# Shared attention buffers filled a stage early, and group ends issued some turns later, in a hybrid decoder layer

### What is the reference?

```python
h = rms_norm(x, norm_w) * (1 + scale) + shift
q_sb, k_sb, v_sb, g_sb, c_q, c_kv, k_rope, g_mla = split(h @ w_in)
# stick-breaking attention, head width 64, strictly causal
z = (q_sb @ k_sb.T) / 8
log_keep = where(strict, log_sigmoid(-z), 0)
after = cumsum(log_keep, reverse=True) - log_keep
o_sb = (where(strict, exp(log_sigmoid(z) + after), 0) @ v_sb) * silu(g_sb)
# latent attention, head width 96 for q and k, 64 for v, causal softmax
q = rope(rms_norm(rms_norm(c_q) @ w_uq));  k, v = from(rms_norm(c_kv) @ w_ukv, k_rope)
o_mla = (softmax(causal(q @ k.T / sqrt(96))) @ v) * silu(g_mla)
out = x + gate * (concat(o_sb, o_mla) @ w_out)
```

### What does the change do?

The key, query and value buffers of the two attentions become one set. `attend_sb` first loads only keys and the last group's queries of its first head, part of them from ScalarE's queue, and during its last pair of heads it loads high keys, queries and values of `attend_mla`'s first head. The output weights get buffers of their own and are loaded during `attend_mla`'s last pair. The high and low copies of a group's end move by two turns in `attend_sb`, by three in `attend_mla`, where the quotient moves by one. The token stage has blank lines added and no instruction changed.

```diff
-        buf = {x: [m.sb(f"{x}{i}", [P, S], F32R) for i in range(2)] for x in ("kk", "qh", "ql")}
-        v = [m.sb(f"v{i}", [P, NB, P], F32R) for i in range(2)]
+        buf = {"kk": shared.kh, "qh": shared.qh, "ql": shared.ql}
+        v = shared.v
...
-            for hp in range(2):
-                load_qk(0, hp)
+            late = slice((GROUPS - 1) * GW, S)
+            for at in range(2):
+                sp.dma_start(buf["kk"][0][at * HD:(at + 1) * HD, :].bitcast(F32), qk[at, H * HD:H * HD + HD, :]
+                             ).then_inc(s_first, 16)
+            for dst, l in (("qh", 0), ("ql", 1)):
+                for at in range(2):
+                    sp.dma_start(buf[dst][0][at * HD:(at + 1) * HD, 0:late.start].bitcast(F32), qk[l, 0:HD, 0:late.start]
+                                 ).then_inc(s_qk[0], 16)
+
+            sp.sem_inc(s_qk[0], 32)
             load_v(0, 0)
+            load_qk(0, 1)
...
                 if not last:
-                    sp.wait_ge(s_z, it * U + U // 2)
-                    sp.sem_inc(s_step, 1)
                     load_qk(it + 1, 0)
...
+                else:
+
+                    for dst, which, l, sem in ((shared.qh, 0, 0, shared.s_qkh), (shared.kh, 1, 0, shared.s_qkh),
+                                               (shared.ql, 0, 1, shared.s_qkl)):
+                        sp.dma_start(dst[0][0:QK, :].rearrange("p (n c) -> p n c", n=NB).bitcast(F32),
+                                     qkM[which, l, :, :, 0:P].rearrange("n p c -> p n c")).then_inc(sem, 16)
...
+                else:
+                    sp.dma_start(v[0][:].bitcast(F32), vM[:, :, 0:P].rearrange("n p c -> p n c")).then_inc(shared.s_v, 16)
...
+            late = slice((GROUPS - 1) * GW, S)
+            for dst, l in (("qh", 0), ("ql", 1)):
+                for at in range(2):
+                    act.dma_start(buf[dst][0][at * HD:(at + 1) * HD, late].bitcast(F32), qk[l, 0:HD, late]
+                                  ).then_inc(s_first, 16)
...
-                for body, after in ((half_sum, AFTER), (high, AFTER + 1)):
+                for body, after in ((half_sum, AFTER), (high, AFTER + 3)):
...
-                for body, after in ((finish, AFTER), (low, AFTER + 2)):
+                for body, after in ((finish, AFTER), (low, AFTER + 4)):
...
-                  gate=LAG, quotient=LAG + 2, mh=LAG + 2, ml=LAG + 3)
-    TAIL = LAG + 3
+                  gate=LAG, quotient=LAG + 3, mh=LAG + 5, ml=LAG + 6)
+    TAIL = LAG + 6
...
-            load_qk(0, 0)
-            load_v(0, 0)
+
+            sp.dma_start(kl[0][0:QK, :].rearrange("p (n c) -> p n c", n=NB).bitcast(F32),
+                         qkS[1, 1, :, :, 0:P].rearrange("n p c -> p n c")).then_inc(s_qkl[0], 16)
...
+                if last:
+                    for k in range(KD):
+                        sp.dma_start(wout.w[k][:], t["w_out"][0, k * P:(k + 1) * P, :]).then_inc(wout.s_w, 16)
...
-            for k in range(KD):
-                sp.dma_start(w[k][:], t["w_out"][0, k * P:(k + 1) * P, :]).then_inc(s_w[k], 16)
-                if k in (1, 3):
-                    load(k // 2, k // 2)
+            for b in range(2):
+                load(b, b)
...
+            act.wait_ge(wout.s_w, 16 * KD)
             for k in range(KD):
-                act.wait_ge(s_w[k], 16)
                 nc.scalar.activation(wh[:, k, :], w[k][:], ACT.Copy).then_inc(s_wh, 1)
```

More of the change, by code:

```diff
@@ L47 @@
 Tables = namedtuple('Tables', 'cc ss')
+Shared = namedtuple('Shared', 'kh qh ql v s_qkh s_qkl s_v')
+OutWeights = namedtuple('OutWeights', 'w s_w')
 class Stage:
@@ L1298, in turns_through, with attend_sb @@
         return self.groups[group]["turns"] if group >= 0 else self.groups[group + self.G]["turns"] - self.T
-def attend_sb(nc, t, qk, vS, gates, mix):
+def attend_sb(nc, t, qk, vS, gates, mix, shared, qkM, vM):
     plan = Plan()
@@ L1343, in attend_sb @@
         s_qk = [m.sem(f"qk{i}") for i in range(2)]
+        s_first = m.sem("first")
         s_v = [m.sem(f"v{i}") for i in range(2)]
@@ L1419, in body @@
                 load_v(it, 1)
+                sp.wait_ge(s_z, it * U + U // 2)
+                sp.sem_inc(s_step, 1)
                 if not last:
-                    sp.wait_ge(s_z, it * U + U // 2)
-                    sp.sem_inc(s_step, 1)
                     load_qk(it + 1, 0)
-                    sp.wait_ge(s_pv, it * T + T // 2)
-                    sp.sem_inc(s_step, 1)
+                else:
[3 more added lines that the diff above has]
+                                     qkM[which, l, :, :, 0:P].rearrange("n p c -> p n c")).then_inc(sem, 16)
+                sp.wait_ge(s_pv, it * T + T // 2)
+                sp.sem_inc(s_step, 1)
+                if not last:
                     load_v(it + 1, 0)
+                else:
+                    sp.dma_start(v[0][:].bitcast(F32), vM[:, :, 0:P].rearrange("n p c -> p n c")).then_inc(shared.s_v, 16)
                 for g in (3, 2):
@@ L1541, in _ @@
             slot(PAIRS, plan.rest)
-            for x in range(AFTER + 2):
+            for x in range(AFTER + 5):
                 group_ends(PAIRS, x)
@@ L1634, in unit @@
                 hp, i = u["head"], u["g"] * QG + u["r"]
-                if n in (0, U // 2):
+                if n == 0 and isinstance(it, int):
+                    pe.wait_ge(s_first, 96)
+                elif n in (0, plan.groups[0]["units"] if isinstance(it, int) else 0, U // 2):
                     pe.wait_ge(s_qk[hp], it * 96 + 96)
@@ L1753, in at, with attend_mla @@
         return found
-def attend_mla(nc, t, qkS, vS, gates, mix):
+def attend_mla(nc, t, qkS, vS, gates, mix, shared, wout):
     plan = Turns()
@@ L1783, in attend_mla @@
         maskr = [m.sb(f"maskr{i}", [P, P], F32R) for i in range(2)]
-        kh, kl, qh, ql = ([m.sb(f"{x}{i}", [P, S], F32R) for i in range(2)] for x in ("kh", "kl", "qh", "ql"))
-        v = [m.sb(f"v{i}", [P, NB, P], F32R) for i in range(2)]
+        kh, qh, ql, v = shared.kh, shared.qh, shared.ql, shared.v
+        kl = [m.sb(f"kl{i}", [P, S], F32R) for i in range(2)]
         w = [m.sb(f"w{i}", [P, GW]) for i in range(RING)]
@@ L1807, in attend_mla @@
         s_rows = m.sem("rows")
-        s_qkh = [m.sem(f"qkh{i}") for i in range(2)]
-        s_qkl = [m.sem(f"qkl{i}") for i in range(2)]
-        s_v = [m.sem(f"v{i}") for i in range(2)]
+        s_qkh = [shared.s_qkh, m.sem("qkh1")]
+        s_qkl = [shared.s_qkl, m.sem("qkl1")]
+        s_v = [shared.s_v, m.sem("v1")]
         s_gate = m.sem("gate")
@@ L2169, in _, with output @@
             run(pe, dict(piece=piece, pm=to_row, turn=scores, product=product, spread=spread, sum=over_keys))
-def output(nc, t, keep, mix_sb, mix_mla, out):
+def output(nc, t, keep, mix_sb, mix_mla, out, wout):
     with ExitStack() as ctx:
@@ L2177, in output @@
         s_step = m.sem("step")
-        w = [m.sb(f"w{i}", [P, D]) for i in range(KD)]
+        w = wout.w
         wh = m.sb("wh", [P, KD, D], F32R)
@@ L2185, in output @@
         po = [m.ps(f"po{i}", [P, D]) for i in range(2)]
-        s_w = [m.sem(f"w{i}") for i in range(KD)]
         s_wh = m.sem("wh")
@@ L2319, in build @@
         early.close()
[L2320 to L2323, removed]
+        sems = [nc.alloc_semaphore(x) for x in ("first_qkh", "first_qkl", "first_v", "w_out")]
+        with ExitStack() as both:
+            shared = Shared(*([both.enter_context(nc.sbuf_tensor(f"{x}{i}", [P, S], F32R)) for i in range(2)]
+                              for x in ("keys", "q_hi", "q_lo")),
+                            [both.enter_context(nc.sbuf_tensor(f"values{i}", [P, NB, P], F32R)) for i in range(2)],
+                            *sems[0:3])
+            attend_sb(nc, t, qk_sb.rearrange("l n p s -> l (n p) s"), v_sb, gates[0:4], mix_sb, shared, qk_mla, v_mla)
+            wout = OutWeights([ctx.enter_context(nc.sbuf_tensor(f"w_out{k}", [P, D], F32, side="right"))
+                               for k in range(KD)], sems[3])
+            attend_mla(nc, t, qk_mla, v_mla, gates[4:8], mix_mla, shared, wout)
+        output(nc, t, keep, mix_sb, mix_mla, out, wout)
+        nc.clear_and_free_semaphores([s_slab, s_hs, *sems])
         nc.all_engine_barrier()
```

### What did one profiled run look like?

One profiled execution on the slowest core, in us unless ns is written; L12 is line 12 of the kernel. 1 busy time (PEld: TensorE's weight loads), 2 busy tenths in 40 slices (PEclk: granted clock), 3 DMA queues, 4 the chain that ended last, 5 costly groups with the idle time before them and its releaser, 6 DMA issues. The chain is left out here.

```text
span 2163.4 us, 32782 instructions
## 1 busy us (share of the span) xinstructions
PE 1924.4 (89%) x9697; PEld 1571.3 (73%) x9697; DVE 1239.1 (57%) x1862; ACT 953.3 (44%) x1894; POOL 1011.9 (47%) x1035
## 2 busy tenths in 40 slices
PE   6389999997999997598989889499999999985998
PEld 1258888886999996377777777278787887874886
DVE  1731111114555555598989888378787888872111
ACT  1521111114333333377767667367676775762000
POOL 0400000000333333199889889567777776781122
PEclk9689999998999998699999999789899998997999
DMA  8326563445455554732517150453342534105664
GB/s 293 106 78 185 155 180 107 136 151 186 163 195 185 187 179 136 180 72 62 142 36 180 32 125 0 110 115 79 78 107 51 117 78 86 52 20 194 194 183 147
DMA packets 225371, 273.69 MB, mean 127 GB/s; under 512 B 13776, under 2 KB 161520, under 8 KB 219616
## 3 DMA queue, kind: packets, MB, share of 16 engines
q1 hardware_dynamic: 219936, 259.76, 42.4%
q10 hardware_dynamic: 5312, 12.58, 1.8%
HBM read 159.06 MB, written 109.05 MB: 124 GB/s over the span
## 5 line engine op out<-in xcount | busy, mean ns | idle before, releaser
L1944 POOL TENSOR_TENSOR mla_wl<-mla_w,mla_wh 128x512 fp32r<-128x512 f32 (+1 forms) x320 | 374.6, 1184 | 158.5 <-ACT mla_wh L1980 150.6
L1465 POOL TENSOR_TENSOR sb_wl<-sb_wf,sb_wh 128x512 fp32r<-128x512 f32 (+2 forms) x240 | 285.5, 1190 | 19.2
L1563 DVE TENSOR_TENSOR_SCAN sb_w<-sb_kp,sb_w,sb_beside 128x512 f32<-128x512 f32 x192 | 245.4, 1278 | 36.9 <-ACT sb_kp L1486 20.6
L1979 ACT ACTIVATE mla_w<-mla_zt 128x512 f32<-128x512 f32 (+1 forms) x320 | 170.6, 533 | 126.8 <-PE mla_zt L2133 62.9
L568 PE MATMUL pt_po<-h_hi,pt_wh 128*128 128x512 f32 x512 | 200.3, 391 | 9.4 <-DVE pt_wl L499 9.4
L569 PE MATMUL pt_po<-h_lo,pt_wh 128*128 128x512 f32 x512 | 199.9, 390 | 0.0
L570 PE MATMUL pt_po<-h_hi,pt_wl 128*128 128x512 f32 x512 | 199.9, 390 | 0.0
L2021 DVE TENSOR_REDUCE mla_nmx<-mla_zn 128x1 f32<-128x512 f32 (+2 forms) x320 | 191.8, 601 | 11.2 <-PE mla_zn L2100 7.3
L1486 ACT ACTIVATE sb_kp<-sb_z 128x512 f32<-128x512 f32 (+3 forms) x320 | 168.4, 530 | 33.7 <-PE sb_z L1646 16.1
L1643 PE MATMUL sb_z<-sb_kk,sb_qh 128*128 128x512 f32 (+3 forms) x320 | 132.8, 415 | 54.8 <-ACT sb_kp L1486 30.3
L1463 POOL CAST sb_wh<-sb_wf 128x512 fp32r<-128x512 f32 (+2 forms) x240 | 142.1, 592 | 72.3 <-ACT sb_wf L1497 61.8
(11 more groups left out here) (229 smaller groups left out, 4384.5 us busy)
## 6 DMA issues: line engine op xcount, KB each, us to landing
mod_wada<-in_w_ada SPq DMA_DIRECT2D x6, 2048.0 KB, 8.4
qk_mla<-tk_th SPq DMA_DIRECT2D x64, 192.0 KB, 2.1
qk_mla<-tk_tl SPq DMA_DIRECT2D x64, 192.0 KB, 2.3
mod_x<-in_x ACTq DMA_DIRECT2D x16, 512.0 KB, 4.2
pt_w<-in_w_feat SPq DMA_DIRECT2D x16, 512.0 KB, 6.0
hT<-h_hi SPq DMA_DIRECT2D x16, 512.0 KB, 3.6
hT<-h_lo SPq DMA_DIRECT2D x16, 512.0 KB, 5.2
qk_sb<-pt_oh SPq DMA_DIRECT2D x32, 256.0 KB, 2.5
```

Source lines behind the costliest of these rows:

```text
L1465: nc.gpsimd.tensor_tensor(wl[i][:, lo:GW], wf[i][:, lo:GW], wh[i][:, lo:GW].bitcast(F32), ALU.subtract).then_inc(s_plo, 1)
L1563: nc.vector.tensor_tensor_scan(kept, keeps, beside[:, 0:b - a], 1.0 if u["n"] == 0 else w[u["g"]][:, u["r"], b:b + 1], ALU.mult, ALU.bypas ...
L1944: nc.gpsimd.tensor_tensor(wl[i][:, cols], w[i][:, cols], wh[i][:, cols].bitcast(F32), ALU.subtract).then_inc(s_lo, 1)
L1979: nc.scalar.activation(w[i][:, cols], zt[x % 2][:, cols], ACT.Exp).then_inc(s_w, 1)
```

### How long did it take before?

| | |
|---|---|
| median of 3 runs | 2162.2 us (2160.57 to 2168.74) |
| time of the profiled execution | 2165.11 us, span 2163.4 us |
| TensorE (PE) busy | 1924.4 us, 89% |
| TensorE weight loads (PEld) | 1571.3 us, 73% |
| VectorE (DVE) busy | 1239.1 us, 57% |
| GpSimd (POOL) busy | 1011.9 us, 47% |
| ScalarE (ACT) busy | 953.3 us, 44% |
| mean granted clock of TensorE | 0.933 |

### Did it help?

The kernel now needs 2.8% less time.

The kernel after takes 2100.0 us in the median (2098.4 to 2106.6) against 2161.4 us before (2158.2 to 2168.7): a ratio of 0.9717, 95% interval 0.9685 to 0.975. That is 61 us less, outside the range of the prediction on the fast side.

What follows compares the result with a forecast made beforehand. TensorE, busy for 1924.4 us, was taken to set the end; its waits were to shrink by 8 + 6.5 + 9 + 15 + 7 = 45.5 us, 41 after some came back: 2121 us, 2102 to 2142 in 8 cases of 10.

Steps and rivals of the forecast that it cites:

- the term for these ends: Softmax stage's group ends: issuing the copies later removes most of TensorE's 10.2 us of waits for ScalarE's exponentials, 7 us.
- The way to slower: Both attentions: filling gaps lowers granted clock from about 0.93 to 0.89, costing some 43 us, near 2183 us; slower: 0.04.
- Group ends of the stick-breaking stage: Issuing the copies later there removes half of TensorE's 30.3 us of waits for ScalarE's kept fractions, 15 us.
- Start of the stick-breaking stage: TensorE's 22.1 us wait on the low queries' load: 1.5 MB come first, on two queues, about 8 us less.
- Start of the softmax stage: TensorE's 17.9 us wait on keys shrinks only until the stage's masks are ready, 6.5 us less.
- Output stage: Weight loads leave it, the first mix load still follows the last store: 9 us off 16.8 and 5.1 us.
- The other four terms of the forecast: Stick-breaking start 8 us, softmax start 6.5, output stage 9, stick-breaking group ends 15.

### Why was the prediction wrong in its size?

The direction was right, and so was the mechanism as far as it went: the measured gain is 61 us, the forecast one was 41 us, and the kernel ended 2 us below the range of 2102 to 2142 us.

**The main cause of the outcome** is the end of the groups in the softmax stage. Before, ScalarE waited there for a product of VectorE, 16 times for 25.9 us in all; behind it TensorE stood still for a microsecond or two, and then, at eleven of the sixteen ends, its granted clock dropped to 1.2 GHz for 3 to 7 us. Moving the copies by three turns (and the quotient by one) took away nearly all of these waits and every such drop inside the stage. With that move alone the kernel took 2127.2 us against 2163.0 us, 36 us less, and inside the stage the mean clock went from 0.94 to 1.00.

**The step that failed** is the term for these ends: 7 us, taken as most of TensorE's 10.2 us of waits for the exponentials. It counted the standing still and left out what followed it. With the move alone the stage shrank by 37.7 us: 12.2 us less standing still, and 25.5 us less busy time for the same matmuls. That the busy time is the clock's was shown by leaving the ends where they were and putting zero-adding matmuls in front of the stall: ScalarE still waited 25.3 us, TensorE's standing still in the stage fell by less (26.4 to 16.8 us) than the 15 us of added work, and yet the clock was 1.00 and the kernel 19 us faster.

The number could have been had from the trace before. The lower level is half of the full clock, so inside the stage a clock of 0.94 over 509 us means 2 x 0.06 x 509 = 61 us at the lower level; by this estimate half of that, 30 us, is what a stage without those stretches can win, and 26 us were measured. The Trainium skill, page "TensorE: Matmul & The Clock Gate", counts so in its section "Terms": low-clock time times the share of the clock that is missing; the trace agrees, 30 us against 26. In its section "HAM oscillation — how this bites in real kernels" the Trainium skill tells of waits for transfers that bring the clock down at every tile; here waits on ScalarE and VectorE of 1.34 and 1.10 us did the same.

**The way to slower** that the prediction named, a clock that falls when the gaps are filled, had the wrong sign: filling the gaps raised the clock, from 0.92 to 0.97 over the softmax stage and from 0.96 to 0.98 over the stick-breaking one.

**Group ends of the stick-breaking stage:** 15 us were forecast, half of TensorE's 30.3 us of waits for the kept fractions; with that move alone the stage lost 12.9 us. The size came out near, but in part by luck: the wait fell by 18 us and 10 us came back as a new wait for VectorE's low parts, which leaves 8 us, and 6.4 of the 12.9 us were busy time of TensorE at a higher clock, the same part that the forecast left out.

**Start of the stick-breaking stage:** 8 us were forecast, the wait fell by 2.2 us (22.1 to 19.9). The prediction took it that 1.5 MB "come first". They do not: the second queue's quarter of the queries runs beside all that the first queue holds. Transfers of the kernel after in these 20 us (what, KB each, median us from issue to landing):

```profile
q_hi<-qk_sb SPq DMA_DIRECT2D x2, 384.0 KB, 10.3
q_lo<-qk_sb SPq DMA_DIRECT2D x2, 384.0 KB, 12.8
...
q_hi<-qk_sb ACTq DMA_DIRECT2D x2, 128.0 KB, 6.1
q_lo<-qk_sb ACTq DMA_DIRECT2D x2, 128.0 KB, 11.3
```

Of the 128 KB pieces, the two of the high queries landed after 6.1 us, but the two of the low queries, on which the first matmul waited, after 11.3 us, about as late as 384 KB pieces that it does not need. From the first issue to that matmul, 870.0 to 884.7 us, the first queue moved 2.46 MB and the second 0.52 MB. The Trainium skill, page "DMA: Bandwidth & Descriptors", section "Queues, rings and completion order", says that a DMA engine takes turns between the queues that have work for it; the trace agrees in that both queues moved data side by side. Issuing the late queries ahead of everything else on one queue was not tried.

**Start of the softmax stage:** 6.5 us were forecast. The wait fell by 5.7 us (18.0 to 12.2), up to the masks as argued, but 3 us came back right behind it, as waits for the first maxima (2.2 us before, 5.2 after). The timeline of VectorE in the kernel after:

```profile
1376.88 1.22 DVE L2122 CAST mla_kl<-mla_zeros 1x2048 fp32r<-1x2048 f32 x1 [7.86 <-POOL mla_maskf L1973]
...
1380.31 1.22 DVE L2122 CAST q_lo<-mla_zeros 1x2048 fp32r<-1x2048 f32 x1
1381.56 1.29 DVE L2060 TENSOR_REDUCE mla_nmx<-mla_zn 128x1 f32<-128x512 f32 x2
```

VectorE fills four rows with zeros, from 1376.9 to 1381.5 us, before it reaches the first maximum, and TensorE waits 3.4 us for that maximum. Before, this work was hidden behind the loads.

**Output stage:** 9 us were forecast out of the 16.8 us wait at its start and 5.1 us of waits for weight remainders; 0.6 us of the wait and 6.9 us of the stage were measured. The waits for the remainders, in the kernel before

```profile
PE out_po L2278 <- DVE out_wl L2250: 5.1, 2, 4.4
```

are gone after. Of the 6.9 us, 4.3 us are less standing still, and 2.6 us are busy time of TensorE, whose clock in this stage went from 0.96 to 0.98. The weight loads were out of the way, but the first mix load still waited for the last store and the barrier. Beside the early loads, that wait was 14.4 us with the group ends at their old turns and 16.2 us with them moved; with the loads as before, 16.8 us, and 17.8 us with the softmax ends moved alone. Both pairs of traces point to the moved copies, of which the last two now come behind the last matmul, but this was not tested by itself.

The terms as measured, from the two traces: 2.2 and 2.7 us at the two attention starts (5.7 less the 3 that came back), 7.5 us at the output, 13.0 us and 37.9 us in the two attentions (the softmax stage's 34.9 and the 3 that its start took back), and 1.9 us ahead of it all, where nothing was changed. That makes 65.2 us of span; the medians differ by 61.4 us. The other four terms of the forecast were too large by some 13 us together, which hid part of the 31 us that the softmax ends were short.

### What carries over to other kernels?

Before a stall of TensorE is priced by its length, look at the granted clock behind it: here 26 us of standing still in one stage, 10 of them waits for ScalarE, went with 61 us at half clock, which cost 26 us more. The price is in the trace of the kernel before, as granted clock below one inside a stage that is otherwise busy. When an in-order engine feeds TensorE, an instruction that waits for a third engine is better issued when its input is long there; and where such a wait can't be moved, a little harmless work for TensorE in front of it can pay more than it costs, as 15 us of added matmuls did here (19 us gained).

### What was not expected of the hardware?

Short waits were enough: behind 1.34 and 1.10 us of standing still, with five matmuls between the two, the granted clock was at 0.52 and 0.62 in the next two stretches of 4 us. With zero-adding matmuls in front of the first of them it stayed at 1.00, though a wait of 1.08 us was left in place of the second. With the softmax ends moved alone, 13 waits for VectorE's maxima of up to 1.1 us, 7.8 us in all, were left inside the stage, and its clock was 1.00: none of these lowered it.

Loads on a second queue gained little on those on the first: the first two of 128 KB landed after 6.1 us, but the next two only after 11.3 us, beside 384 KB pieces with 10.3 and 12.8 us.
